# Modulation blocks as row products on VectorE for 21 of the 36, spread over the first sixteen stages and the attention's first

## What was changed

The blocks 8 to 10, 13 to 15 and 21 to 35 leave TensorE. Their weights are stored transposed, with an output per partition and its 1024 inputs along the partition. The two vectors are loaded as rows, broadcast to all partitions, and go through SiLU in the first stage. VectorE then makes one operation, an elementwise product with the row and its sum, for each quarter of a block and each vector; from block 28 on only the vector of x is needed. These 136 operations have places in the list of positions. The load of the next block's quarter waits for the last operation on that quarter. The bias table that used the second row's buffer is loaded in the stage with index 15 instead of index 1. The 11 blocks that stay on TensorE get new positions.

```diff
-MOD_AT = [(0, 3), (0, 7), (0, 11), (0, 15), (0, 19), (1, 3), (2, 5), (2, 12), (2, 19), (3, 5), (4, 2), (4, 6),
-          (6, 1), (6, 5), (8, 3), (8, 9), (8, 15), (9, 0), (9, 6), (10, 3), (10, 12), (11, 0), (11, 7),
-          (12, 6), (12, 15), (13, 2), (13, 9), (14, 6), (14, 12), (14, 18), (15, 3), (15, 8)]
+MOD_AT = {4: (0, 3), 5: (0, 7), 6: (0, 11), 7: (0, 15), 11: (2, 4), 12: (2, 11), 16: (4, 2), 17: (4, 6), 18: (6, 1),
+          19: (6, 5), 20: (8, 5)}
+HEAD_BLOCKS = (0, 1, 2, 3)
+PE_BLOCKS = HEAD_BLOCKS + tuple(sorted(MOD_AT))
+DOT_BLOCKS = tuple(m for m in range(MODS) if m not in PE_BLOCKS)
+ONE_VECTOR_FROM = 28
+
+
+def dot_places():
+
+    tail = [(19, 1), (20, 1), (21, 1)]
+    full = [(k, 2) for k in range(10)] + [(10, 1)]
+    late = [(k, 1) for k in range(16, 22)]
+    between = [(k, 1) for k in (0, 2, 3, 7, 9, 10)] + late
+    for n, places in [(0, tail), (1, full), (2, tail), (3, full), (8, late),
+                      (9, [(k, 2) for k in range(7)] + [(k, 1) for k in range(7, 11)]),
+                      (10, between), (11, [(k, 1) for k in range(10)] + [(10, 2)]), (12, late),
+                      (13, [(k, 1) for k in range(10)]),
+                      (14, [(k, 1) for k in (0, 2, 3, 16, 17, 18, 19, 20, 21)]), (15, [(k, 1) for k in range(11)]),
+                      (16, [(k, 1) for k in range(4)])]:
+        for k, count in places:
+            for _ in range(count):
+                yield n, k
 ...
+def vectors_of(m):
+
+    return 1 if m >= ONE_VECTOR_FROM else 2
+
+
+DOTS = [(m, q, v) for m in DOT_BLOCKS for q in range(4) for v in range(vectors_of(m))]
+DOT_STAGE = list(dot_places())
+DOT_NUMBER = {dot: n for n, dot in enumerate(DOTS)}
 
 
 ...
-        for m, (s, p) in enumerate(MOD_AT):
+        for m, (s, p) in MOD_AT.items():
             if s == n:
-                mod_pos[at["pos"] + p] = m + 4
-                mod_unit[m + 4] = at["dense"] + (3 if kind == "cin" else 2) * (p + 1)
+                mod_pos[at["pos"] + p] = m
+                for q in range(4):
+                    mod_unit[m, q] = at["dense"] + (3 if kind == "cin" else 2) * (p + 1)
+        for dot, (s, p) in zip(DOTS, DOT_STAGE):
+            if s == n:
+                dot_pos.setdefault(at["pos"] + p, []).append(dot)
+                mod_unit[dot[:2]] = at["dense"] + 2 * (p + 1)
 ...
+            c_row = sb("c_row", [P, 4, T], F32, c1)
 ...
+        def dot(dve, m, q, v):
+
+            n = DOT_NUMBER[m, q, v]
+            if n == 0:
+                dve.wait_ge(S("rows_ready"), 2)
+            if v == 0:
+                dve.wait_ge(S(f"mod_landed{q}"), 64 + 16 * (m - 3))
+            column = 4 * m + q
+            chunk = modraw[:, q, :].rearrange("p (a t) -> p a t", a=4)
+            products = chunk
+            if v < vectors_of(m) - 1:
+                products = sq[:, :, :].rearrange("p a (b t) -> p (a b) t", b=2)
+                if n >= 2:
+                    dve.wait_ge(S("dotted"), n - 1)
+            dve.scalar_tensor_tensor(products, chunk, 1.0, (c_row, biasA)[v][:, :, :], ALU.mult, ALU.mult,
+                                     accum_out=MOD[:, m // 18, column % 72, v:v + 1]).then_inc(S("dotted"), 1)
+            if q == 3 and v == vectors_of(m) - 1:
+                dve.wait_ge(S("dotted"), n + 1)
+                target = MOD[:, :, :, :].rearrange("p l n v -> p (l n) v")[:, 4 * m:4 * m + 4, 0:v + 1]
+                b = VEC["bmod"] + 4 * m
+                dve.tensor_tensor(target, target, vec[:, b:b + 4].unsqueeze(2).broadcast_to([P, 4, v + 1]),
+                                  ALU.add).then_inc(S("mod_added"), 1)
+                dve.wait_ge(S("mod_added"), 2 * m - DOT_BLOCKS.index(m) + 1)
+                coefficients(dve, m, v + 1)
 
 ...
             def load_mod(m, q):
-                if m >= 4:
-                    sp.wait_ge(S("mod_summed"), m)
-                sp.dma_start(mod_tile(m, q), wmod[m, q]).then_inc(S(f"mod_landed{m % 4}"), 16)
+                if m >= 4 and m - 1 in PE_BLOCKS:
+                    sp.wait_ge(S("mod_summed"), PE_BLOCKS.index(m - 1) + 1)
+                elif m >= 4:
+                    sp.wait_ge(S("dotted"), DOT_NUMBER[m - 1, q, vectors_of(m - 1) - 1] + 1)
+                sp.dma_start(mod_tile(m, q), wmod[m, q]).then_inc(S(f"mod_landed{m if m < 4 else q}"), 16)
+
+            def load_mod_after(m, q):
+
+                if m == 4:
+                    return 3 + q
+                return MOD_UNIT[m - 1, q] + 8 + (q if m - 1 in PE_BLOCKS else 0)
 
 ...
                 for m in range(4, MODS):
-                    first = max(MOD_UNIT[m - 1] + 8, 0) if m > 4 else 3
-                    if first <= d < first + 4:
-                        load_mod(m, d - first)
+                    for q in range(4):
+                        if load_mod_after(m, q) == d:
+                            load_mod(m, q)
 ...
+                    if c["n"] == 0 and k in (2, 4):
+                        row = (c_row, biasA)[k // 2 - 1]
+                        act.wait_ge(S("small_loaded"), 64)
+                        act.activation(row[:, :, :], row[:, :, :], ACT.Silu).then_inc(S("rows_ready"), 1)
 ...
+            act.dma_start(c_row[:, :, :].rearrange("p a t -> p (a t)"), crow[0:1, :].broadcast_to([P, D])).then_inc(S("small_loaded"), 16)
+            act.dma_start(biasA[:, :, :].rearrange("p a t -> p (a t)"), crow[1:2, :].broadcast_to([P, D])).then_inc(S("small_loaded"), 16)
             act.wait_ge(S("c_loaded"), 32)
 ...
                 if c["n"] == 1:
                     act.wait_ge(S("skew_stored"), 16)
+                elif c["n"] == 15:
+                    act.wait_ge(S("dotted"), DOT_NUMBER[ONE_VECTOR_FROM - 1, 3, 1] + 1)
                     act.dma_start(biasA[:, :, :], skewed).then_inc(S("atab_loaded"), 16)
 ...
+                for m, q, v in DOT_POS.get(p, ())[-1:]:
+                    dot(dve, m, q, v)
 ...
                     if k % 2:
                         position_dve(c, k // 2)
+                    else:
+                        for m, q, v in DOT_POS.get(c["pos"] + k // 2, ())[:-1]:
+                            dot(dve, m, q, v)
 ...
-    return np.ascontiguousarray(a["w_mod"].reshape(2, 4, 2, P, 18, 512).transpose(0, 4, 1, 3, 2, 5).reshape(MODS, 4, P, D))
+    rows = a["w_mod"].reshape(2, 4, 2, P, 18, 512).transpose(0, 4, 1, 3, 2, 5).reshape(MODS, 4, P, D)
+    columns = a["w_mod"].transpose(0, 2, 1).reshape(MODS, 4, P, D)
+    return np.stack([columns[m] if m in DOT_BLOCKS else rows[m] for m in range(MODS)])
 ...
+        crow=np.stack([a["c"].reshape(D), a["c_ctx"].reshape(D)]),
```

More of the change, by code:

```diff
@@ L68 @@
 POSITIONS = dict(gu=FC, dn=FC // 2, cin=DC, cout=DC // 2, qkv=4)
-MOD_AT = [(0, 3), (0, 7), (0, 11), (0, 15), (0, 19), (1, 3), (2, 5), (2, 12), (2, 19), (3, 5), (4, 2), (4, 6),
-          (6, 1), (6, 5), (8, 3), (8, 9), (8, 15), (9, 0), (9, 6), (10, 3), (10, 12), (11, 0), (11, 7),
-          (12, 6), (12, 15), (13, 2), (13, 9), (14, 6), (14, 12), (14, 18), (15, 3), (15, 8)]
+MOD_AT = {4: (0, 3), 5: (0, 7), 6: (0, 11), 7: (0, 15), 11: (2, 4), 12: (2, 11), 16: (4, 2), 17: (4, 6), 18: (6, 1),
[23 more added lines that the diff above has]
+DOT_NUMBER = {dot: n for n, dot in enumerate(DOTS)}
 def make_first():
-    stages, weights, mod_pos, mod_unit = [], [], {}, {}
+    stages, weights, mod_pos, mod_unit, dot_pos = [], [], {}, {}, {}
     at = dict(dense=0, pos=0, ffn=0, hid=0, conv=0, chain=1, post=0, wide=0)
@@ L132, in make_first @@
     stages[-1]["hz"] = newest[1]
-    return stages, weights, mod_pos, mod_unit, at, b + 12
-FIRST, WEIGHTS, MOD_POS, MOD_UNIT, REACHED, NEXT_WEIGHT = make_first()
+    return stages, weights, mod_pos, mod_unit, dot_pos, at, b + 12
+FIRST, WEIGHTS, MOD_POS, MOD_UNIT, DOT_POS, REACHED, NEXT_WEIGHT = make_first()
 def make_plan():
@@ L221, with build @@
 NVEC = vec_columns()
-def build(nc, xin, wst, wmod, cvec, vecs, ctabs, attabs, mixtabs, bup, relb, onehot, out):
+def build(nc, xin, wst, wmod, cvec, crow, vecs, ctabs, attabs, mixtabs, bup, relb, onehot, out):
     es = ExitStack()
@@ L432, in mod_block @@
         def mod_block(pe, m):
[L434 to L438, removed]
+            if m < 4:
+                pe.wait_ge(S(f"mod_landed{m}"), 64)
+            else:
+                if m == 4:
+                    pe.wait_ge(S("init"), 2)
+                else:
+                    pe.wait_ge(S("coef_ready"), m)
+                for q in range(4):
+                    pe.wait_ge(S(f"mod_landed{q}"), 64 + 16 * (m - 3))
             for q in range(4):
@@ L445, in mod_evacuate @@
         def mod_evacuate(act, m):
[L447 to L450, removed]
+            n = PE_BLOCKS.index(m)
+            act.wait_ge(S("mod_summed"), n + 1)
+            if n >= 2:
+                act.wait_ge(S("mod_turned"), n - 1)
+            act.activation(modb[:, n % 2, :], ps[:, mod_sum_bank(m), 0:T], ACT.Copy).then_inc(S("mod_evac"), 1)
         def mod_turn(pe, m):
-            pe.wait_ge(S("mod_evac"), m + 1)
+            at = PE_BLOCKS.index(m)
```

(26 more changed lines are left out.)

## The program it belongs to

```python
def adaln_in(x, g, shift, scale):
    return rmsnorm(x, g) * (1 + scale) + shift

def adaln_out(x, y, g, gate, weight):
    return x + weight * gate * rmsnorm(y, g)

def ffn_sublayer(x, mod, k, g_pre, g_post, w_gu, w_down):
    h = adaln_in(x, g_pre, mod[k], mod[k + 1])
    return adaln_out(x, swiglu(h, w_gu, w_down), g_post, mod[k + 2], HALF_STEP)
...
```

## Baseline

| what | before |
|---|---|
| median of three runs | 2788.02 us (2786.2 to 2788.61) |
| the profiled execution: its time, its span | 2785.79 us, 2784.0 us |
| TensorE matmuls busy | 2708.9 us (97%) |
| VectorE busy | 1814.2 us (65%) |
| ScalarE busy | 1340.9 us (48%) |
| GpSimd busy | 800.4 us (29%) |
| chain that ended last | TensorE 89%, VectorE 7%, ScalarE 2% |
| granted TensorE clock | 0.996 of full speed |

### One profiled run, no edit

How to read it: one execution, slowest core, us unless ns; L and a number is a source line. 1 busy time by engine, 2 the same in 40 slices (tenths; PEclk the granted TensorE clock), 3 DMA queues, 4 the chain that set the end, 5 groups by cost and what they waited for, 6 DMA issues and landing times.

```text
span 2784.0 us, 59491 instructions
## 1 busy us (share of the span) xinstructions
PE 2708.9 (97%) x23696; PEld 2595.9 (93%) x23696; DVE 1814.2 (65%) x2505; ACT 1340.9 (48%) x1872; POOL 800.4 (29%) x768
## 2 busy tenths in 40 slices
PE   6999999999999999999999999999999999999999
PEld 4999999999999999999976998999889999987999
DVE  4755746787647557567466765766876666588764
ACT  3434434445445444444445444445764454477543
POOL 1322412124314224134001330321743223046330
PEclk9999999999999999999999999999999999999999
DMA  8766666575666766666621454565325655641554
GB/s 313 259 249 213 242 240 215 200 254 204 243 237 220 247 207 228 240 220 240 244 78 61 159 182 158 184 201 192 130 78 195 202 179 192 202 156 62 179 191 158
DMA packets 151712, 546.44 MB, mean 196 GB/s; under 512 B 16688, under 2 KB 20576, under 8 KB 151136
## 3 DMA queue, kind: packets, MB, share of 16 engines
q1 hardware_dynamic: 147632, 534.84, 55.8%
q10 hardware_dynamic: 3888, 8.86, 0.9%
HBM read 541.80 MB, written 1.84 MB: 195 GB/s over the span
## 4 chain that ended last, share of the span: by engine, by line
PE 89%; DVE 7%; ACT 2%; issue 1%; DMA 1%; ACTq 1%; SPq 0%; DVEq 0%
PE ps L414 28%; PE ps L416 27%; PE ps L415 27%; PE ps L441 2%; DVE w_lo L394 2%; DMA modraw<-wmod 1%; PE ps L825 1%; PE ps L809 1%; PE ps L798 1%; ACT w_hi L386 0%; ACTq L1562 0%; DVE xT L1956 0%; DVE h_lo L1606 0%; DVE xT L1972 0%; PE ps L893 0%
## 5 line engine op out<-in xcount | busy, mean ns | idle before, releaser
L394 DVE TENSOR_TENSOR w_lo<-raw,w_hi 128x1024 fp32r<-128x1024 f32 x874 | 1128.6, 1308 | 601.1 <-ACT w_hi L386 599.5
L414 PE MATMUL ps<-h_hi,w_hi 128*128 128x256 f32 (+1 forms) x4928 | 1383.8, 281 | 25.6 <-DVE h_lo L1606 13.0
L415 PE MATMUL ps<-h_lo,w_hi 128*128 128x256 f32 (+1 forms) x4928 | 1366.6, 277 | 0.0
L416 PE MATMUL ps<-h_hi,w_lo 128*128 128x256 f32 (+1 forms) x4928 | 1366.0, 277 | 0.0
L386 ACT ACTIVATE w_hi<-raw 128x1024 fp32r<-128x1024 f32 x874 | 894.5, 1053 | 482.1 <-PE ps L416 477.9
L414 PEld LDWEIGHTS ps<-h_hi,w_hi 128*128 128x128 f32 x4928 | 927.9, 188 | 47.3 <-issue 27.8
L415 PEld LDWEIGHTS ps<-h_lo,w_hi 128*128 128x128 f32 x4928 | 929.6, 189 | 0.8
L416 PEld LDWEIGHTS ps<-h_hi,w_lo 128*128 128x128 f32 x4928 | 928.9, 189 | 0.0
L2270 POOL CAST u_hi<-ut 128x256 fp32r<-128x256 f32 (+1 forms) x258 | 246.8, 957 | 1296.6 <-DVE ut L1764 738.4
L414 PE MATMUL ps<-u_hi,w_hi 128*128 128x256 f32 (+1 forms) x2064 | 575.4, 279 | 0.5 <-DVE ut L1658 0.2
L415 PE MATMUL ps<-u_lo,w_hi 128*128 128x256 f32 (+1 forms) x2064 | 570.0, 276 | 0.0
(11 more groups left out here) (317 smaller groups left out, 1747.3 us busy)
## 6 DMA issues: line engine op xcount, KB each, us to landing
raw<-wst SPq DMA_DIRECT2D x874, 512.0 KB, 3.7
modraw<-wmod SPq DMA_DIRECT2D x132, 512.0 KB, 5.3
headraw<-wmod SPq DMA_DIRECT2D x12, 512.0 KB, 10.0
mtab<-mixtabs ACTq DMA_DIRECT2D x2, 1673.5 KB, 7.0
xT<-xin ACTq DMA_DIRECT2D x2, 1024.0 KB, 23.2
atab<-attabs ACTq DMA_DIRECT2D x1, 1024.0 KB, 5.9
out<-xT SPq DMA_DIRECT2D x1, 1024.0 KB, 4.8
skew<-sqb ACTq DMA_DIRECT2D x1, 768.0 KB, 3.3
```

The source lines that it names most:

```text
L394: dve.tensor_tensor(w_lo[:, s, :], raw[:, s, :], w_hi[:, s, :], ALU.subtract).then_inc(S("lo_ready"), 1)
L414: pe.matmul(psum, wh, hi, start=start, stop=False)
L415: pe.matmul(psum, wh, lo, start=False, stop=False)
L416: return pe.matmul(psum, wl, hi, start=False, stop=stop)
```

## On the chip

Run time went down by 1.5%.

The changed kernel takes 2744.57 us (median of four runs, 2742.04 to 2746.16) against 2787.67 us before; the ratio is 0.9845, with a 95% interval of 0.9828 to 0.9862. The predicted time was 2745 us.

The account below looks back on a forecast made before the run. TensorE was taken to bound the stages the change touches. 2788 us, less 46 for the removed blocks, plus 4 for the head, gave 2746, taken as 2745 for small gaps; 8 times in 10 between 2733 and 2758 us.

Parts of the forecast that it names:

- the work of 21 modulation blocks: First sixteen stages, TensorE: 21 blocks removed, 1.84 us of products and 0.37 us of transposes each, 46 us off the end.
- VectorE's new work: 136 products added on VectorE, priced at 1.31 us each, about 178 us, off the chain if they fit.
- VectorE's lead: Condition of the gain: VectorE keeps its weight splits four units ahead of TensorE.
- The head: Before TensorE's first block: two more 512 KB loads issued ahead of ScalarE's activation cost 2 to 8 us, likeliest 4.
- the gaps: Small gaps around the removed blocks, for which the forecast was taken as 2745 instead of 2746 us.
- The strongest way to the other side: Crowded stages: products take about 2.6 us, 60 of them lose about 60 us, end near 2800; chance of slower 0.03.

## Looking back

### Why the prediction was right

**Where the gain came from.** The prediction said that TensorE bounds the first sixteen stages and that the work of 21 modulation blocks taken out there comes off the end. This is the main cause, and it is shown: with only TensorE's 16 products and two transposes per block put back, on other data, the kernel took 2789.68 us, 45.1 us more than the changed kernel's 2744.57 and within its interval equal to the kernel before. Predicted were 46 us, 1.84 for the products and 0.37 for the transposes. The products did stand at 1.84 us on the chain; the transposes only at 0.22, because the 0.37 was read from the head; in mid-stage they took 0.22 in the kernel before too. Sixteen products fit into 1.84 us although each of their 32 records lasts 379 ns. The kernel spreads them over four groups of output partitions, and they come 0.058 us apart, while sixteen records of the same 379 ns with 128 output columns take 3.45 us in mid-stage, 0.216 us each. The Trainium skill, page TensorEngine Tiling (Array Packing), section Tiling Modes, says that tiles of the array can work in parallel; the trace agrees with it, by 0.058 against 0.216 us.

**What VectorE's new work cost.** The prediction priced the 136 products at 1.31 us each by the weight split of the same shape, 178 us in all, and held that they fit. They took 1.217 us each, 165 us. With one element left of each product the kernel took 2740.54 us, so that 165 us of added VectorE work cost the changed kernel 4 us, 3.4 of them in the attention's first stage. In a down projection with two products per position VectorE worked 60.52 of 70 us and TensorE 70.00 of 70, and up to the attention TensorE never waited for a low weight part. So the condition that the prediction set, VectorE's lead, held.

**What the prediction did not name.** Four of the products lie in the attention's first stage, where VectorE's norm chain sets TensorE's waits. Two of them stood on that chain, 1.15 us each; TensorE's waits there went from 2.5 to 3.6 and from 0.5 to 2.0 us, and behind them its granted clock fell to 0.83 of full speed in the mean of 10 us. The stage lost 5.5 us. With the four products moved to free positions of earlier stages the kernel took 2738.72 us, 5.85 less, and the stage itself got 4.0 us shorter: both waits were back at 2.5 and 0.5 us, and the second stretch at the lower clock was gone. The first stretch at 0.83 stayed, and with it 1.5 us whose cause is open.

**The head.** The prediction put two more loads issued ahead of the first activation at 4 us, by neighbours that had been held 12.18 and 1.42 us in issuing. They took 0.79 and 0.75 us on the chain, and the first weight matmul came 1.65 us later. This term was mis-sized by its neighbours: the long hold fell on the load ahead of them alone.

**The sum.** The head costs 1.65 us, the stages gain 48.65, the attention's first stage loses 5.5, and the rest of the kernel takes 0.4 us more: 41.1 us between the profiled executions, 43.1 between the medians. The forecast of 43 us (2788 to 2745) rests on the right main term, but that it came out to the microsecond is luck: its errors partly cancelled. The head was put 2.35 us too dear, the stages 1.65 us too low (46 and 1 for the gaps, against 48.65), and the 5.5 us of the attention's first stage were missing; what is left of that, 1.9 us, is the distance between the two ways to measure, 41.1 and 43.1 us. Of the stages' 48.65 us the TensorE instructions account for 45.1; the rest was not isolated.

**The strongest way to the other side.** The prediction said that products of about twice the time would overrun the down projections with two per position, and put the end near 2800 us. With each product done twice, and the weight buffers and all behind them at the same addresses, the kernel took 2791.11 us; TensorE then waited 27.4 us in 49 waits for low weight parts, and VectorE was busy 39.47 of 40 us. All of these waits lie around the stages with two products per position. So the mechanism is real, and the loss is 46.5 us, less than the estimate of 60; the waits are 27.4 us of it, and the rest was not followed.

### What to carry to other kernels

When one engine is busy without a pause, price its removed instructions by their rows on the chain in mid-stage, and count the added work on another engine as free only stage by stage: here 86% busy cost nothing and 99% cost as much as the change had gained. Look for the short stages in which the engine that takes the work over sets the waits of the bound one; there two operations of 1.15 us cost about 4 us, by longer waits and by the clock behind one of them. In an experiment that adds a buffer, keep the addresses of all the others, and compare a part that the edit does not touch before reading anything else.

### What the runs showed of the hardware

Moving the weight buffers and everything behind them by 32 bytes per partition cost 67.5 us (2858.58 against 2791.11 us, with the same instructions), about half of it in the part from the attention's first score product to the end. Waits don't explain it. Over that part TensorE has the same matmuls to make and the granted clock reads 0.99 in both kernels, but the matmuls take longer. The windows hold that part of each kernel, first with the shift and then without; their columns are the window, its us, the busy us and instructions of TensorE's matmuls, its weight loads, VectorE, ScalarE and GpSimd, then the clock and the DMA:

```profile
1486.40:2857.10 1370.70, 1333.33 (x10935) 1273.82 (x10934) 901.86 (x1424) 693.21 (x1068) 423.03 (x450) 0.99 0.47 156
```

```profile
1452.10:2789.90 1337.80, 1298.18 (x10936) 1237.82 (x10934) 902.00 (x1424) 693.23 (x1068) 423.36 (x450) 0.99 0.48 160
```

TensorE is busy 1333.33 us with the shift and 1298.18 without; the other engines' busy times agree within 0.4 us. Which of the moved buffers matters, and whether relative to which other one, was not tried.

In the attention's first stage the granted clock fell to 0.83 in one stretch of 10 us also with TensorE's wait ahead of it no longer than before the change (2.5 us), where it had stayed at 1.00 before. The stretch behind the wait then took 4.63 us instead of 3.00. What tells the two cases apart stays open.
